# Differential attention scores from two-part fp32r queries and keys, 512 keys to a matmul

**Trace summary.** The page is one execution under the profiler, slowest core; times in us unless marked ns, Lnnn a source line. Parts: engine busy times, 40 slices in busy tenths (PEclk is TensorE's granted clock), DMA queues, the critical chain, the costliest instruction groups (busy, mean ns, idle before and its releaser), DMA issues.

```text
span 1945.2 us, 26098 instructions
## 1 busy us (share of the span) xinstructions
PE 1926.4 (99%) x9893; PEld 1537.2 (79%) x9893; DVE 1041.9 (54%) x1446; ACT 759.2 (39%) x947; POOL 80.5 (4%) x77
## 2 busy tenths in 40 slices
PE   8999999999999999999999999999999999999998
PEld 6778888888888778777888888887777788888887
DVE  7747855677357676565442243246668554323423
ACT  5472343455224344444432133134455533212412
POOL 0020001000000010000100000020000010000001
PEclk9999999999999999999999999999999999999999
DMA  6223112232332253222223223232322133223231
GB/s 233 87 89 112 43 66 66 90 105 65 108 108 78 76 147 101 66 66 86 87 89 106 87 90 105 87 127 85 103 85 81 44 93 102 87 94 101 86 98 54
DMA packets 146484, 178.95 MB, mean 92 GB/s; under 512 B 3549, under 2 KB 140381, under 8 KB 143968
## 3 DMA queue, kind: packets, MB, share of 16 engines
q1 hardware_dynamic: 143008, 160.44, 25.4%
q0 software_dynamic: 3104, 17.10, 2.7%
q10 hardware_dynamic: 288, 0.26, 0.0%
HBM read 173.48 MB, written 2.20 MB: 90 GB/s over the span
## 4 chain that ended last, share of the span: by engine, by line
PE 97%; DVE 2%; ACT 1%; issue 0%; DMA 0%; DVEq 0%; ACTq 0%
PE bank L808 29%; PE bank L809 28%; PE bank L810 28%; PE bank L929 2%; PE bank L1442 2%; PE bank L1459 1%; PE bank L935 1%; PE bank L923 1%; PE bank L1263 1%; PE bank L1316 1%; DVE w_lo L1538 0%; PE bank L1022 0%; PE bank L1030 0%; PE bank L987 0%; PE bank L956 0%
## 5 line engine op out<-in xcount | busy, mean ns | idle before, releaser
L808 PE MATMUL bank<-n_hi,w_hi 128*128 128x512 f32 x1504 | 612.1, 407 | 7.2 <-DVE w_lo L1554 6.7
L809 PE MATMUL bank<-n_lo,w_hi 128*128 128x512 f32 x1504 | 597.9, 398 | 0.0
L810 PE MATMUL bank<-n_hi,w_lo 128*128 128x512 f32 x1504 | 592.0, 394 | 0.0
L1533 ACT ACTIVATE w_hi<-raw 128x2048 fp32r<-128x2048 f32 x152 | 291.3, 1916 | 766.6 <-PE bank L810 764.2
L1538 DVE TENSOR_TENSOR w_lo<-raw,w_hi 128x2048 fp32r<-128x2048 f32 x152 | 348.7, 2294 | 280.4 <-ACT w_hi L1533 278.5
L808 PEld LDWEIGHTS bank<-n_hi,w_hi 128*128 128x128 f32 x1504 | 282.9, 188 | 84.5 <-issue 14.8
L808 PE MATMUL bank<-ff_hi,w_hi 128*128 128x512 f32 x848 | 336.7, 397 | 1.4 <-DVE w_lo L1538 1.4
L809 PE MATMUL bank<-ff_lo,w_hi 128*128 128x512 f32 x848 | 337.3, 398 | 0.0
L810 PEld LDWEIGHTS bank<-n_hi,w_lo 128*128 128x128 f32 x1504 | 282.7, 188 | 68.1
L809 PEld LDWEIGHTS bank<-n_lo,w_hi 128*128 128x128 f32 x1504 | 283.1, 188 | 66.2 <-issue 5.0
L810 PE MATMUL bank<-ff_hi,w_lo 128*128 128x512 f32 x848 | 333.2, 393 | 0.0
(11 more groups left out here) (337 smaller groups left out, 1489.9 us busy)
## 6 DMA issues: line engine op xcount, KB each, us to landing
raw<-in_mlp_w_in SPq DMA_DIRECT2D x32, 1024.0 KB, 5.3
raw<-in_mlp_w_out SPq DMA_DIRECT2D x32, 1024.0 KB, 5.0
raw<-in_w_up SPq DMA_DIRECT2D x22, 1024.0 KB, 5.1
raw<-in_w_units SPq DMA_DIRECT2D x14, 1024.0 KB, 4.8
raw<-in_a_w_qkv SPq DMA_DIRECT2D x12, 1024.0 KB, 5.2
raw<-in_b_w_qkv SPq DMA_DIRECT2D x12, 1024.0 KB, 5.2
b_bias<-bias_table POOLq DMA_DIRECT2D x16, 448.0 KB, 4.4
raw<-in_w_down SPq DMA_DIRECT2D x8, 768.0 KB, 4.3
```

The source lines that it names most:

```text
L808: nc.tensor.matmul(b[:, :], w_hi[:, j % 2, cols], hi, start=start, stop=False)
L809: nc.tensor.matmul(b[:, :], w_hi[:, j % 2, cols], lo, start=False, stop=False)
L810: return nc.tensor.matmul(b[:, :], w_lo[:, j % 2, cols], hi, start=False, stop=final)
L1533: act.activation(w_hi[:, s, :], raw[:, s, :], ACT.Copy).then_inc(hi_ready, 1)
```

**Old kernel.**

| | before |
|---|---|
| time, median of 3 runs | 1947.49 us (1946.89 to 1947.76) |
| the profiled execution | 1947.58 us, span in the profile 1945.2 us |
| TensorE matmul busy | 1926.4 us, 99%, 9893 records |
| TensorE weight load busy | 1537.2 us, 79% |
| VectorE busy | 1041.9 us, 54% |
| ScalarE busy | 759.2 us, 39% |
| mean granted clock of TensorE | 0.998 |
| chain that ended last | PE 97%, DVE 2%, ACT 1% |

**Computes.**

```python
def differential_attention(xn, w_qkv, lam, subln_g, w_o, rel_bias, lambda_init):
    qkv = xn @ w_qkv
    q, k, v = jnp.split(qkv, 3, axis=-1)
    q = q.reshape(B, S, B_HEADS, 2, HEAD_DIM_2) * (HEAD_DIM_2 ** -0.5)
    k = k.reshape(B, S, B_HEADS, 2, HEAD_DIM_2)
    v = v.reshape(B, S, B_HEADS, 2 * HEAD_DIM_2)
    ...
    def block_fn(args):
        ...
        logits = jnp.einsum('bqhjd,bkhjd->bhjqk', q_blk, k).astype(jnp.float32) + bias[None]
        p = jax.nn.softmax(logits, axis=-1)
        a = p[:, :, 0] - lam_full * p[:, :, 1]
        return jnp.einsum('bhqk,bkhe->bqhe', a.astype(v.dtype), v)
    ...
    o = rms_norm(o, subln_g) * (1.0 - lambda_init)
    return o.reshape(B, S, B_HEADS * 2 * HEAD_DIM_2) @ w_o
```

**Modification.** Queries and keys of the differential attention are no longer multiplied as fp32. Of each head's tile of queries and of keys ScalarE makes a copy rounded to fp32r (`rounded`), and VectorE the rest, tile minus copy (`rest`). A block's scores are then three fp32r products (round x round, round x rest, rest x round) for each half of the rows, all 512 keys in one matmul, summed in the PSUM. The rest overwrites the whole tile it came from; tile and rounded copy have four slots each for queries and for keys, so heads 4 to 7 take the places of heads 0 to 3, behind waits. The result of a head is now kept in the place of its values; its squares go to the slot of the rounded keys (heads 0 to 3) or to the place of the mixer's input (heads 4 to 7; those of 4 and 5 are made after the projection has ended), and the rounded output of the head to the slots of the first scores. The places of many pieces in the step tables are moved; the diff shows two of the tables, the others change in the same way.

```diff
-        _, b_q, b_k, b_v, b_bias, b_stage, b_lam, b_small = region(
-            ("n_behind", [P, 2 * KD * SEQ], F32), ("b_q", [P, KD, SEQ], F32), ("b_k", [P, KD, SEQ], F32),
+        b_behind, b_whole, b_v, b_bias, b_stage, b_lam, b_small = region(
+            ("n_behind", [P, 2 * KD, SEQ], F32), ("b_whole", [P, 4, B_SLOTS, SEQ], F32),
             ("b_v", [P, DIFF_HEADS, TOK, P], F32), ("b_bias", [P, 2, 2, 896], F32), ("b_stage", [P, 2, SEQ], F32),
             ("b_lam", [P, 4, HD], F32), ("b_small", [P, 48], F32))
+        _, b_parts = region(("parts_behind", [P, 2 * KD, SEQ], F32), ("b_parts", [P, 4, B_SLOTS, SEQ], F32R))
...
+        B_OUT_HI = [b_parts[:, part, slot, :] for slot in range(2) for part in range(4)]
+
+        def b_rest(kind, h):
+            return b_parts[:, 2 * kind, h % B_SLOTS, :]
+
+        def b_round(kind, h):
+            return b_parts[:, 2 * kind + 1, h % B_SLOTS, :]
+
+        def b_sum(h):
+            return b_v[:, h, :, :].rearrange("p k d -> p (k d)")
+
+        def b_square(h):
+            return b_whole[:, 3, h, :] if h < 4 else b_behind[:, KD + h, :]
+
+        def b_tile(kind, h):
+
+            return b_whole[:, 2 * kind, h % B_SLOTS, :]
...
-        B_SCORES = {35: 0, 41: 1, 47: 2, 52: 3, 56: 4, 61: 5, 69: 6, 77: 7, 82: 8, 86: 9, 89: 10, 98: 11, 101: 12, 106: 13,
-                    110: 14, 116: 15, 130: 16, 134: 17, 139: 18, 141: 19, 144: 20, 151: 21, 155: 22, 161: 23, 164: 24, 168: 25,
-                    175: 26, 178: 27, 186: 28, 189: 29}
+        B_SCORES = {33: 0, 40: 1, 46: 2, 51: 3, 56: 4, 62: 5, 66: 6, 77: 7, 82: 8, 86: 9, 89: 10, 98: 11, 103: 12, 105: 13,
+                    113: 14, 117: 15, 130: 16, 134: 17, 139: 18, 140: 19, 144: 20, 151: 21, 155: 22, 161: 23, 163: 24, 168: 25,
+                    176: 26, 180: 27, 188: 28, 189: 29}
...
-        B_HIGH = {145: (0, 1), 163: (2, 3)}
-        B_LOW = {155: (0, 1), 179: (2, 3)}
-        B_SCORED = {33: 0, 43: 1, 45: 2, 49: 3, 56: 4, 61: 5, 67: 6, 79: 7, 83: 8, 87: 9, 92: 10, 98: 11, 101: 12, 108: 13,
-                    113: 14, 115: 15, 132: 16, 135: 17, 139: 18, 142: 19, 150: 20, 151: 21, 155: 22, 160: 23, 165: 24, 168: 25,
...
+        B_ROUND = {17: 0, 18: 1, 25: 2, 36: 3, 54: 4, 63: 5, 70: 6, 79: 7, 105: 8, 118: 9, 123: 10, 125: 11, 140: 12, 148: 13,
+                   155: 14, 169: 15}
+        B_REST = {18: 0, 24: 1, 28: 2, 40: 3, 59: 4, 65: 5, 72: 6, 83: 7, 109: 8, 116: 9, 124: 10, 139: 11, 143: 12, 154: 13,
+                  158: 14, 171: 15}
...
+        B_TILES = [(u, tile) for u, (kind, r) in enumerate(UNIT_KINDS[1]) if kind < 2 for tile in range(2)]
...
-            project(pe, p_o[1], ATT_HI, ATT_LO, begun=1)
+            project(pe, p_o[1], B_OUT_HI, ATT_LO, begun=1)
...
         def length_sums_b(pe, part):
-            head_sums(pe, ("brms", part), lambda h: b_k[:, h, :], at("brms_sq"), B_HEADS[part], mean_head)
+            head_sums(pe, ("brms", part), b_square, at("brms_sq"), B_HEADS[part], mean_head)
...
-                ins = one_head_sums(pe, b, h, b_k[:, h, :], at("brms_sq"), h, mean_head)
+                ins = one_head_sums(pe, b, h, b_square(h), at("brms_sq"), h, mean_head)
                 if h == 3:
                     ring_filled(ins)
+                else:
+                    ins.then_inc(at("brms_summed"), 1)
...
         def block_scores(pe, n):
...
 
             h, i = divmod(n, 4)
             if i == 0:
-                pe.wait_ge(bank_free, p_qkv.g0 + B_KEYS[h] + 3)
+                pe.wait_ge(at("b_rest"), B_TILES.index((B_KEYS[h], h % 2)) + 1)
             b = [ring_group(pe, ("bs", n, j)) for j in range(2)]
-            for c in range(TOK):
+            for k, (q_of, k_of) in enumerate(((b_round, b_round), (b_round, b_rest), (b_rest, b_round))):
                 for j in range(2):
-                    rows, keys_of = slice(64 * j, 64 * j + 64), slice(c * P, c * P + P)
-                    ins = nc.tensor.matmul(b[j][:, keys_of], b_q[rows, h, i * P:(i + 1) * P], b_k[rows, h, keys_of], start=True, stop=True)
-                    if c == TOK - 1:
+                    rows = slice(64 * j, 64 * j + 64)
+                    ins = nc.tensor.matmul(b[j][:, :], q_of(0, h)[rows, i * P:(i + 1) * P], k_of(1, h)[rows, :],
+                                           start=k == 0, stop=k == 2)
+                    if k == 2:
                         ring_filled(ins)
...
             def high(h):
                 ring_taken(act, ("brms_b", h))
-                done(act, act.activation(ATT_HI[h], b_q[:, h, :], ACT.Copy), at("att_hi"), KD + h + 1)
+                if h == 0:
+                    act.wait_ge(ring_ready, ring_at["bs", 23, 1] + 1)
+                done(act, act.activation(B_OUT_HI[h], b_sum(h), ACT.Copy), at("att_hi"), KD + h + 1)
+
+            def rounded(n):
+                u, tile = B_TILES[n]
+                kind, r = UNIT_KINDS[1][u]
+                h = 2 * r + tile
+                if tile == 0:
+                    act.wait_ge(at("b_tile0"), u + 1)
+                else:
+                    act.wait_ge(bank_free, ph.g0 + u + 3)
+                if kind and h >= B_SLOTS:
+                    if h < 7:
+                        act.wait_ge(at("brms_summed"), h - B_SLOTS + 1)
+                    else:
+                        act.wait_ge(ring_ready, ring_at["brms", 0] + 1)
+                done(act, act.activation(b_round(kind, h), b_tile(kind, h), ACT.Copy), at("b_round"), n + 1)
...
             def head_out(h):
                 b = ring_read(act, ("bo", h))
-                ring_done(act, act.activation(b_q[:, h, :], b[:, :], ACT.Copy), ("bo", h))
-                done(act, act.activation(b_k[:, h, :], b_q[:, h, :], ACT.Square), at("brms_sq"), h + 1)
+                ring_done(act, act.activation(b_sum(h), b[:, :], ACT.Copy), ("bo", h))
+                if h < 4 or h > 5:
+                    square(h)
+
+            def square(h):
+                if h == 4:
+                    act.wait_ge(w_used, ph.u0 + 12)
+                done(act, act.activation(b_square(h), b_sum(h), ACT.Square), at("brms_sq"), h + 1)
...
+                if step in B_ROUND:
+                    rounded(B_ROUND[step])
...
+            square(4)
+            square(5)
...
-                to = b_stage[:, tile, :] if kind == 2 else (b_q, b_k)[kind][:, 2 * r + tile, :]
+                if kind < 2 and r >= 2:
+                    dve.wait_ge(ring_ready, ring_at["bs", 4 * (2 * r + tile - B_SLOTS) + 3, 1] + 1)
+                to = b_stage[:, tile, :] if kind == 2 else b_tile(kind, 2 * r + tile)
...
+            def rest(n):
+                u, tile = B_TILES[n]
+                kind, r = UNIT_KINDS[1][u]
+                h = 2 * r + tile
+                dve.wait_ge(at("b_round"), n + 1)
+                done(dve, dve.tensor_tensor(b_rest(kind, h), b_tile(kind, h), b_round(kind, h).bitcast(F32), ALU.subtract),
+                     at("b_rest"), n + 1)
...
-                done(dve, dve.tensor_tensor(ATT_LO[h], b_q[:, h, :], ATT_HI[h].bitcast(F32), ALU.subtract), at("att_lo"), KD + h + 1)
+                done(dve, dve.tensor_tensor(ATT_LO[h], b_sum(h), B_OUT_HI[h].bitcast(F32), ALU.subtract), at("att_lo"), KD + h + 1)
...
+                if step in B_REST:
+                    rest(B_REST[step])
```

More of the change, by code:

```diff
@@ L34 @@
 DIFF_HEADS = 8
+B_SLOTS = 4
 LAMBDA_INIT = 0.8 - 0.6 * math.exp(-0.3)
@@ L425, in build @@
         B_UNITS, B_STEPS = 4 * DIFF_HEADS, 12 * 2 * KD
[L426 to L430, removed]
+        B_DIFFS = {41: 0, 46: 1, 54: 2, 58: 3, 64: 4, 67: 5, 73: 6, 81: 7, 87: 8, 95: 9, 97: 10, 105: 11, 110: 12, 115: 13,
+                   120: 14, 129: 15, 138: 16, 139: 17, 143: 18, 150: 19, 157: 20, 161: 21, 162: 22, 166: 23, 171: 24, 176: 25,
+                   177: 26, 188: 27}
@@ L431, in build @@
+        B_TURNED = {45: 0, 51: 1, 59: 2, 62: 3, 70: 4, 72: 5, 77: 6, 85: 7, 93: 8, 99: 9, 103: 10, 108: 11, 115: 12, 122: 13,
+                    127: 14, 130: 15, 139: 16, 146: 17, 151: 18, 154: 19, 161: 20, 165: 21, 169: 22, 173: 23, 183: 24, 189: 25,
                     190: 26}
-        B_SCORES = {35: 0, 41: 1, 47: 2, 52: 3, 56: 4, 61: 5, 69: 6, 77: 7, 82: 8, 86: 9, 89: 10, 98: 11, 101: 12, 106: 13,
-                    110: 14, 116: 15, 130: 16, 134: 17, 139: 18, 141: 19, 144: 20, 151: 21, 155: 22, 161: 23, 164: 24, 168: 25,
-                    175: 26, 178: 27, 186: 28, 189: 29}
+        B_SCORES = {33: 0, 40: 1, 46: 2, 51: 3, 56: 4, 62: 5, 66: 6, 77: 7, 82: 8, 86: 9, 89: 10, 98: 11, 103: 12, 105: 13,
+                    113: 14, 117: 15, 130: 16, 134: 17, 139: 18, 140: 19, 144: 20, 151: 21, 155: 22, 161: 23, 163: 24, 168: 25,
+                    176: 26, 180: 27, 188: 28, 189: 29}
@@ L435, in build @@
         B_VALUES = {67: (0, (0,)), 70: (0, (1,)), 71: (0, (2,)), 74: (0, (3,)), 88: (1, (0,)), 89: (1, (1,)), 90: (1, (2,)),
-                    93: (1, (3,)), 112: (2, (0,)), 115: (2, (1,)), 116: (2, (2,)), 119: (2, (3,)), 132: (3, (0,)),
```

(32 more changed lines are left out.)

**Effect.** About level: a run takes 0.28% less time than it did.

| | before | changed |
|---|---|---|
| time, median of 13 runs each | 1948.08 us (1946.01 to 1953.34) | 1942.96 us (1940.92 to 1944.63) |
| ratio, 95% interval | | 0.9972 (0.9964 to 0.9980) |
| span in the profile | 1945.2 us | 1942.8 us |
| TensorE matmul records | 9893 | 9573 |
| one block of scores, start to the next piece's start (median of 32) | 1.092 us | 0.894 us |

The account below looks back on a forecast made before the run. The prediction took TensorE to bound the differential attention. From 1947.5 us it took 12.5 for shorter score blocks and added 1 for new waits: 1936 us, range 1931 to 1943.

Parts of the forecast that it names:

- the new block at 0.70 us: Differential attention scores: six fp32r matmuls of 512 keys take 3 steps of 0.23 us; 0.39 saved, 12.5 us over 32 blocks.
- That TensorE is the limit and its saving reaches the end: Differential attention: TensorE is busy 50.00 and 49.63 of 50.00 us, so time removed there comes off the end.
- That the two halves overlap in fp32r: Score blocks: the halves of 64 rows, already partly overlapping at 1.09 us a block, overlap in fp32r too, giving 0.70 us.
- The delay at the start: Start of each score block: a delay of about 0.09 us against the projection's 0.23 us step, which stays.
- The new work on the other engines: Differential attention: 16 roundings on ScalarE (10 us) and 16 subtractions on VectorE (11 us) fit in over some 250 us.
- new waits: Differential attention: slots reused after four heads and the later first scores may cost about 1 us.
- The other side, 1957.5 us: Score blocks: fp32r halves do not overlap, 6 steps, 1.40 us a block, 10 us more in all; slower had chance 0.11.

**Why the prediction was right in its sign and wrong in its size.**

**The main cause.** The kernel gained 5.1 us (1948.08 to 1942.96) where 11.5 were forecast, because a block of scores fell only from 1.092 to 0.894 us and not to 0.70. That is 0.198 us less in the median block; all 32 blocks gave 6.1 us, where the forecast had 12.5, and 5.8 us of it were left in the stage. The failed term of the sum is the new block at 0.70 us, three steps of 0.23 us and nothing else. The steps are just that, 0.233 us, but a block of half-height matmuls also has 0.10 us before its second step that nothing hides, and about 0.09 us at its end until a full-height matmul starts. These 0.2 us were in the old block as well (8 steps of 0.112 are 0.90, not 1.09) and stay. The trace shows it in the weight loads: no load is under way for 0.37 us ahead of the block, and the first begins with the block's first matmul, where in the projection a load begins a step ahead of its matmul. With one product left in each block it took 0.430 us, 0.464 less for two pairs less, so what remains for no pair is 0.20. With three full-height matmuls in its place it took the forecast 0.70 us.

The median of 1942.96 us lies inside the forecast range of 1931 to 1943, by 0.04 us. That is luck: the gain in the blocks was half of the forecast one.

**That TensorE is the limit and its saving reaches the end: right.** It is busy 50.00 of 50.00 and 49.73 of 50.00 us in the two stretches looked at, and its two waits on other engines sum to 0.4 us. 6.1 us less in the blocks gave 5.8 us less in the stage.

**That the two halves overlap in fp32r: right, and the estimate of how far was too low.** The prediction had them overlap "in part" in the old block, since it took 31.8 us busy over 64 records, 0.50 us, as the price of a full-height fp32 record of 512 columns. Busy time over count is longer than a step: in the kernel before, two such records that start at 1357.95 us are busy for 1.02 us, while the next matmul already starts at 1358.41. By start times such a record takes 0.431 us, a quarter of it 0.108, and a pair of 128-column halves 0.112: full overlap. Fp32 with 512 keys in a matmul says the same, 1.059 us a block, which is 2 x 0.431 and 0.20. Had the old block been divided by such steps, 8 x 0.112 = 0.90 would have left 0.19 us of fixed time in sight.

**The delay at the start: right and too narrow.** The prediction kept 0.09 us ahead of the block. The trace has four such parts: 0.093 us ahead of the first half-height matmul, 0.104 before the second step of the block, 0.09 at the end, and 0.106 (0.057 where transposes follow) in the first full-height step after it. With full-height matmuls in the scores all four are gone: starts 0.23 us after the matmul ahead, a block of 0.70, a first step after it of 0.232 against 0.338. They cost the changed kernel up to 0.39 us a block, 12 us in all by this sum, and cost the kernel before as much; with full-height matmuls 8.5 us of it were gained in the stage, as TensorE then waited more on other engines.

The Trainium skill, "TensorEngine Tiling (Array Packing)", Key Properties, says that a change of tiling mode drains the engine; the 0.093 and 0.09 us of these traces agree. The Trainium skill, "TensorE: Matmul & The Clock Gate", LDWEIGHTS (loading the stationary operand), puts a load at the weight's columns divided by 1.2, in ns, whatever the number of rows; for 128 columns that is an estimate of 107 ns. The first step of each block, 0.104 us longer than the others in the changed kernel and 0.102 in the one before, agrees, and so do the loads of the second pair, which begin 0.108 us after those of the first. That the fixed time is a drain and an unhidden load is read from these sizes and from the times of the loads; no run separates the two.

**The new work on the other engines: right.** 16 roundings took 10.1 us and 16 rests 11.1 us, off the path; 1 us was set aside for new waits, and all steps of the stage outside the scores together took 0.28 us more.

**The other side, 1957.5 us: did not happen.** It needed halves that take turns in fp32r. They start 3 to 7 ns apart, and even with all matmuls of one half put ahead of the other's in the program a block took 0.90 us.

**What the change is made of.** Width alone, in fp32, took a block from 1.092 to 1.059 us and the kernel to a ratio of 0.9990. The split alone, in matmuls of 128 keys, took it to 1.486 us and the kernel to 1.0079 of the time before. Together they gave 5.1 us: three products make 12 pairs of 128 keys at 0.112 us each, but only 3 pairs of 512 at 0.233.

Not settled: how much of the 8 to 10 us that the leaner blocks opened (one product, full height) a new order of the pieces could keep. In both runs TensorE began to wait before transposes; the order was left as it was. Also not settled: whether the fixed time comes with half height alone or only with two halves side by side.

**What to carry to other kernels.**

Before a faster form of a short burst is priced, divide its old length by its steps, read from start times and not from busy time over count; what is left over is paid per burst and survives. Here it was 0.2 us in a block of 1.09, and with what lies ahead of and behind the block about 0.4, so fewer and longer bursts of half-height matmuls should save what narrower arithmetic does not; no run tried that. Splitting fp32 into three fp32r products paid with 512 columns in a matmul and did not with 128, where a pair took 0.112 us in either form. The likely floor there is the weight load, at about 0.108 us.

**What was not expected of the hardware.**

- The order of half-height matmuls in the program did not matter: six in the order 1 1 1 2 2 2 started as pairs, the second half's first one 10 ns after the first half's first, and took 0.900 us against 0.894 in alternation. The semaphore increments of the third matmul of each half came on the fifth and the sixth record.
- The return from half height to full height also makes the first full-height step longer, 0.338 us instead of 0.232.
- A pair of half-height fp32r matmuls of 128 columns takes 0.112 us, as much as a pair of fp32 records of 128 columns.
- Two executions differed by 2.6 us in code that both share, 1.6 us of it near 290 us of the span, where the granted clock was 0.97 in one and 0.93 in the other from 250 to 300 us.
